# A hybrid decoder layer on Trainium2: HGRN2 level products from 16-bit parts of q and k, with the tile loops written out

**Trace summary.** The page is one execution under the profiler, slowest core; times in us unless marked ns, Lnnn a source line. Parts: engine busy times, 40 slices in busy tenths (PEclk is TensorE's granted clock), DMA queues, the critical chain, the costliest instruction groups (busy, mean ns, idle before and its releaser), DMA issues.

```text
span 1020.0 us, 20141 instructions
## 1 busy us (share of the span) xinstructions
PE 969.3 (95%) x7502; PEld 713.2 (70%) x7502; DVE 585.3 (57%) x1677; ACT 432.8 (42%) x826; POOL 144.2 (14%) x208
## 2 busy tenths in 40 slices
PE   5798978999999999999999999999999999999987
PEld 3466866579666976597758876697669775887554
DVE  3534768546754666357643775466636763477445
ACT  2633669134722374136513571337313651346321
POOL 4000011111120112011301112011201130111112
PEclk9797998999999999999999999999999999999998
DMA  9994202100110011001100011001101010100413
GB/s 312 324 306 143 84 1 93 53 22 1 42 63 0 21 41 63 0 21 41 60 3 21 0 41 63 0 21 41 63 0 41 0 51 1 43 1 25 117 42 111
DMA packets 46591, 60.62 MB, mean 59 GB/s; under 512 B 2749, under 2 KB 40209, under 8 KB 46525
## 3 DMA queue, kind: packets, MB, share of 16 engines
q1 hardware_dynamic: 46524, 59.86, 17.8%
HBM read 48.90 MB, written 10.95 MB: 59 GB/s over the span
## 4 chain that ended last, share of the span: by engine, by line
PE 87%; DVE 6%; SPq 2%; issue 2%; DMA 1%; ACT 1%; DVEq 0%; ACTq 0%
PE ring L400 64%; PE lev L474 7%; PE aux L517 3%; PE okv L501 2%; PE lev L479 1%; PE okv L503 1%; PE okv L502 1%; SPq L332 1%; PE lev L472 1%; DMA work<-in_ada_w_dram 1%; DVE stat L1146 1%; PE aux L451 1%; PE okv L821 1%; PE aux L487 1%; DVE gbs L1210 1%
## 5 line engine op out<-in xcount | busy, mean ns | idle before, releaser
L400 PE MATMUL ring<-hnh,wih 128*128 128x256 bf16 (+1 forms) x1152 | 291.8, 264 | 3.3 <-DVE wil L1295 3.1
L400 PE MATMUL ring<-hnl,wih 128*128 128x256 f16 (+1 forms) x1152 | 291.7, 264 | 0.0
L400 PE MATMUL ring<-hnh,wil 128*128 128x256 bf16 (+1 forms) x1152 | 291.7, 264 | 0.0
L400 PE MATMUL ring<-woh,work 128*128 128x512 f16 x512 | 162.3, 379 | 0.0
L400 PEld LDWEIGHTS ring<-hnh,wih 128*128 128x128 f16 x1152 | 112.8, 100 | 15.5 <-issue 3.5
L1180 DVE TENSOR_TENSOR qq<-qq,gg 128x256 f32<-128x256 f32 x96 | 40.7, 424 | 143.5 <-PE lev L474 104.6
L400 PEld LDWEIGHTS ring<-hnl,wih 128*128 128x128 f16 x1152 | 110.8, 98 | 13.1
L400 PEld LDWEIGHTS ring<-hnh,wil 128*128 128x128 bf16 x1152 | 110.8, 98 | 12.7
L400 PE MATMUL ring<-wih,hnh 128*128 128x512 f16 (+1 forms) x264 | 100.1, 379 | 0.3 <-ACT kk L861 0.3
L400 PE MATMUL ring<-wih,hnl 128*128 128x512 f16 (+1 forms) x264 | 100.0, 379 | 0.0
L400 PE MATMUL ring<-wil,hnh 128*128 128x512 bf16 (+1 forms) x264 | 100.0, 379 | 0.0
(11 more groups left out here) (317 smaller groups left out, 1582.9 us busy)
## 6 DMA issues: line engine op xcount, KB each, us to landing
xin<-in_x_prompt_dram SPq DMA_DIRECT2D x16, 512.0 KB, 3.4
work<-in_x_prompt_dram SPq DMA_DIRECT2D x16, 512.0 KB, 4.1
out_dram<-work SPq DMA_DIRECT2D x16, 512.0 KB, 2.6
work<-in_ada_w_dram SPq DMA_DIRECT2D x5, 1024.0 KB, 11.4
wol<-in_w_in_dram SPq DMA_DIRECT2D x5, 1024.0 KB, 8.4
woh<-in_ada_w_dram SPq DMA_DIRECT2D x4, 1024.0 KB, 13.1
woh<-in_w_in_dram SPq DMA_DIRECT2D x4, 1024.0 KB, 10.8
work<-in_w_out_dram SPq DMA_DIRECT2D x4, 1024.0 KB, 5.1
```

Source lines behind the costliest of these rows:

```text
L400: last = mm(out, a(k), b(k), start=start and k == ks[0] and j == 0, stop=stop and k == ks[-1] and j == 2)
```

**Timings so far.**

- three executions, median: 1019.97 us
- the profiled execution: 1021.77 us
- its span: 1020.0 us
- mean granted TensorE clock: 0.978
- TensorE busy / weight loads: 969.3 us / 713.2 us
- VectorE / ScalarE / GpSimd busy: 585.3 / 432.8 / 144.2 us
- DMA, mean over the span: 59 GB/s

**Reference program.**

```python
f = lbh + (1.0 - lbh) * jax.nn.sigmoid(frh)
logf = jnp.log(jnp.maximum(f, F_MIN))
k = (1.0 - lbh) * jax.nn.sigmoid(-frh)
...
b = jnp.cumsum(gc, axis=1)
diff = b[:, :, None] - b[:, None, :]
dec = jnp.where(mask, jnp.exp(jnp.where(mask, diff, 0.0)), 0.0)
A = jnp.einsum('bthk,btshk,bshk->bhts', qc, dec, kc)
o = (jnp.einsum('bhts,bshv->bthv', A, vc)
     + jnp.einsum('bthk,bhkv->bthv', qc * jnp.exp(b), S))
```

**Modification.** Four new tensors hold q and k in two 16-bit parts each. Level 0 stays in f32. Before each of the levels 1 to 7, ScalarE copies the changed half of q and of k to the high parts, VectorE subtracts them from qq and kk to get the rests, and TensorE forms the level by `split3`, with 128x128 weights and 64 columns at all levels; L479's smaller products for levels 6 and 7 are gone. `take` updates q and k without waiting for the running level, which no longer reads them, and waits for it before the gate product and the masked copy. Level 0 moves ahead of the second half of IV (first pair) and of XA (second pair). The loops over bodies 1 to 6 are Python loops, so all bodies are written out.

```diff
@@ tensors @@
+        qh, ql = sb("qh", [P, 2 * T], BF16), sb("ql", [P, 2 * T], F16)
+        kh, kl = sb("kh", [P, 2 * T], F16), sb("kl", [P, 2 * T], BF16)
@@ the loops: sp, pe, act, dve, pool @@
-            with pe.Fori(1, BODIES - 1) as n:
+            for n in range(1, BODIES - 1):
@@ level, TensorE @@
-                elif l == 1:
-                    pe.wait_ge(q_f.sem, q_f.at(n, p + 1))
                 else:
-                    pe.wait_ge(q_upd.sem, q_upd.at(n, LEVELS * p + l - 1))
-                    pe.wait_ge(k_upd.sem, k_upd.at(n, LEVELS * p + l - 1))
-                m = 1 << (l - 1) if l else 0
+                    pe.wait_ge(q_lo.sem, q_lo.at(n, LEVELS * p + l))
+                    pe.wait_ge(k_lo.sem, k_lo.at(n, LEVELS * p + l))
                 for hc in range(4):
...
+                        odd = lambda t: blocks(t[:, cols], 1 << (l - 1))[:, :, 1, :]
+                        last = split3(lev[i % 2][:, P // 2 * hc:P // 2 * hc + P // 2], lambda k: kh[:, cols], lambda k: kl[:, cols],
+                                      lambda k: odd(qh), lambda k: odd(ql), (0,), True, True)
@@ body, TensorE @@
                 project_rows(ring[0], IV, 0, 0)
+                level(n, 0, 0)
                 project_rows(ring[0], IV, 0, 1).then_inc(iv_ps.sem, 1)
-                level(n, 0, 0)
...
                 project(ring[0], XA, 0)
-                project(ring[0], XA, 1).then_inc(xa_ps.sem, 1)
...
                 level(n, 1, 0)
+                project(ring[0], XA, 1).then_inc(xa_ps.sem, 1)
@@ ScalarE @@
+            def q_head(n, p, l):
+
+                act.wait_ge(lev_ps.sem, lev_ps.at(n, (LEVELS + 1) * p + l + 1))
+                if l == 0:
+                    act.wait_ge(q_f.sem, q_f.at(n, p + 1))
+                    A(qh[:, :], qq[:, :], ACT.Copy).then_inc(q_hi.sem, 1)
+                else:
+                    act.wait_ge(q_upd.sem, q_upd.at(n, LEVELS * p + l))
+                    odd = lambda t: blocks(t[:, :], 1 << (l - 1))[:, :, 1, :]
+                    A(odd(qh), odd(qq), ACT.Copy).then_inc(q_hi.sem, 1)
+
+            def k_head(n, p, l):
+                if l == 0:
+                    act.wait_ge(k_ok.sem, k_ok.at(n, 2 * p + 2))
+                    act.wait_ge(lev_ps.sem, lev_ps.at(n, (LEVELS + 1) * p))
+                    A(kh[:, :], kk[:, :], ACT.Copy).then_inc(k_hi.sem, 1)
+                else:
+                    act.wait_ge(lev_ps.sem, lev_ps.at(n, (LEVELS + 1) * p + l + 1))
+                    act.wait_ge(k_upd.sem, k_upd.at(n, LEVELS * p + l))
+                    even = lambda t: blocks(t[:, :], 1 << (l - 1))[:, :, 0, :]
+                    A(even(kh), even(kk), ACT.Copy).then_inc(k_hi.sem, 1)
@@ body, ScalarE, first pair @@
+                k_head(n, 0, 0)
                 q_out(n, 0)
                 weights("wi", 4)
+                q_head(n, 0, 0)
                 for t in range(NT):
                     act.wait_ge(iv_ps.sem, iv_ps.at(n, t + 1))
                     A(vv[:, t, :], ring[t][:, :], ACT.Copy).then_inc(v_sb.sem, 1)
                     if t == 0:
                         weights("wi", 5)
+                        heads(n, 0, 1)
+                heads(n, 0, 2)
+                heads(n, 0, 3)
                 for t in range(NT):
+                    heads(n, 0, 4 + 2 * t)
                     act.wait_ge(gb_ps.sem, gb_ps.at(n, t + 1))
                     A(gbs[:, t, :], ring[t][:, :], ACT.Silu).then_inc(gb_sil.sem, 1)
+                    if t == 0:
+                        heads(n, 0, 5)
@@ body, ScalarE, second pair @@
+                k_head(n, 1, 0)
                 q_out(n, 1)
...
+                q_head(n, 1, 0)
                 xa_out(n, 0)
                 weights("wi", 11)
+                heads(n, 1, 1)
+                heads(n, 1, 2)
                 ga_out(n, 0)
+                heads(n, 1, 3)
                 gates_out(n, 0)
+                heads(n, 1, 4)
                 xa_out(n, 1)
                 decay(n, 0)
+                heads(n, 1, 5)
                 root(n, 0)
+                heads(n, 1, 6)
                 ga_out(n, 1)
@@ take, VectorE @@
-                dve.wait_ge(lev_ps.sem, lev_ps.at(n, i + 1))
                 if l == 0:
+                    dve.wait_ge(lev_ps.sem, lev_ps.at(n, i + 1))
...
+                    dve.wait_ge(k_hi.sem, k_hi.at(n, LEVELS * p + 1))
+                    V.tensor_tensor(kl[:, :], kk[:, :], kh[:, :], ALU.subtract).then_inc(k_lo.sem, 1)
+                    dve.wait_ge(q_hi.sem, q_hi.at(n, LEVELS * p + 1))
+                    V.tensor_tensor(ql[:, :], qq[:, :], qh[:, :], ALU.subtract).then_inc(q_lo.sem, 1)
                     return
-                dve.wait_ge(amask.sem, amask.at(n, i))
...
+                dve.wait_ge(q_lo.sem, q_lo.at(n, j))
+                dve.wait_ge(k_lo.sem, k_lo.at(n, j))
...
+                V.tensor_tensor(odd(qq), odd(qq), g[:, :, 0:1].to_broadcast([P, nb, m]), ALU.mult).then_inc(q_upd.sem, 1)
+                V.tensor_tensor(even(kk), even(kk), g[:, :, 1:2].to_broadcast([P, nb, m]), ALU.mult).then_inc(k_upd.sem, 1)
                 o = goff(2 * m)
+                dve.wait_ge(lev_ps.sem, lev_ps.at(n, i + 1))
+                dve.wait_ge(amask.sem, amask.at(n, i))
...
                 V.copy_predicated(a[:, :, :, 1, :], msk, x).then_inc(amask.sem, 1)
+                if l < LEVELS:
+                    dve.wait_ge(q_hi.sem, q_hi.at(n, j + 1))
+                    V.tensor_tensor(odd(ql), odd(qq), odd(qh), ALU.subtract).then_inc(q_lo.sem, 1)
+                    dve.wait_ge(k_hi.sem, k_hi.at(n, j + 1))
+                    V.tensor_tensor(even(kl), even(kk), even(kh), ALU.subtract).then_inc(k_lo.sem, 1)
```

More of the change, by code:

```diff
@@ L188, in build @@
         q_upd, k_upd, g_upd = (Signal(s, 2 * LEVELS) for s in ("q_upd", "k_upd", "g_upd"))
+        q_hi, q_lo, k_hi, k_lo = (Signal(s, 2 * LEVELS) for s in ("q_hi", "q_lo", "k_hi", "k_lo"))
         s_upd, newt_u, yb_ok = Signal("s_upd", 8), Signal("newt_u", 2 * NEWTON), Signal("yb_ok", 8)
@@ L348, in _ @@
                 load_x(2, t)
-            with sp.Fori(1, BODIES - 2) as n:
+            for n in range(1, BODIES - 2):
                 residual(n - 1, 0)
@@ L462, in level @@
                     pe.wait_ge(k_ok.sem, k_ok.at(n, 2 * p + 2))
-                elif l == 1:
-                    pe.wait_ge(q_f.sem, q_f.at(n, p + 1))
-                else:
-                    pe.wait_ge(q_upd.sem, q_upd.at(n, LEVELS * p + l - 1))
-                    pe.wait_ge(k_upd.sem, k_upd.at(n, LEVELS * p + l - 1))
-                m = 1 << (l - 1) if l else 0
+                else:
+                    pe.wait_ge(q_lo.sem, q_lo.at(n, LEVELS * p + l))
+                    pe.wait_ge(k_lo.sem, k_lo.at(n, LEVELS * p + l))
                 for hc in range(4):
-                    q, k = qq[:, P * hc:P * hc + P], kk[:, P * hc:P * hc + P]
+                    cols = slice(P * hc, P * hc + P)
                     if l == 0:
[L472 to L475, removed]
-                    else:
[L477 to L480, removed]
+                        last = mm(lev[i % 2][:, cols], kk[:, cols], qq[:, cols], start=True, stop=True)
+                    else:
+                        odd = lambda t: blocks(t[:, cols], 1 << (l - 1))[:, :, 1, :]
+                        last = split3(lev[i % 2][:, P // 2 * hc:P // 2 * hc + P // 2], lambda k: kh[:, cols], lambda k: kl[:, cols],
+                                      lambda k: odd(qh), lambda k: odd(ql), (0,), True, True)
                 last.then_inc(lev_ps.sem, 1)
@@ L865, in q_out, with heads @@
                 A(qq[:, :], ring[1][:, :], ACT.Copy).then_inc(q_sb.sem, 1)
+            def q_head(n, p, l):
[17 more added lines that the diff above has]
+                    A(even(kh), even(kk), ACT.Copy).then_inc(k_hi.sem, 1)
+            def heads(n, p, l):
+                q_head(n, p, l)
+                k_head(n, p, l)
             def squares_m(n, j):
@@ L1067, in _ @@
             body(0, True, False)
-            with act.Fori(1, BODIES - 1) as n:
+            for n in range(1, BODIES - 1):
                 body(n, False, False)
@@ L1178, in take @@
                 g = products(m)
-                qo, ke = blocks(qq[:, :], m)[:, :, 1, :], blocks(kk[:, :], m)[:, :, 0, :]
-                V.tensor_tensor(qo, qo, g[:, :, 0:1].to_broadcast([P, nb, m]), ALU.mult).then_inc(q_upd.sem, 1)
-                V.tensor_tensor(ke, ke, g[:, :, 1:2].to_broadcast([P, nb, m]), ALU.mult).then_inc(k_upd.sem, 1)
+                odd = lambda t: blocks(t[:, :], m)[:, :, 1, :]
+                even = lambda t: blocks(t[:, :], m)[:, :, 0, :]
+                V.tensor_tensor(odd(qq), odd(qq), g[:, :, 0:1].to_broadcast([P, nb, m]), ALU.mult).then_inc(q_upd.sem, 1)
+                V.tensor_tensor(even(kk), even(kk), g[:, :, 1:2].to_broadcast([P, nb, m]), ALU.mult).then_inc(k_upd.sem, 1)
                 o = goff(2 * m)
+                dve.wait_ge(lev_ps.sem, lev_ps.at(n, i + 1))
+                dve.wait_ge(amask.sem, amask.at(n, i))
```

(4 more changed lines are left out.)

**Forecast.** TensorE, busy 969.3 of 1020.0 us, was taken as the bound. Gains of 2.26 us in each of bodies 1 to 6 (13.6), 2.4 in the last and 0 in the first made 16 us: 1004, range 978 to 1018.

**Effect.** Faster: a run takes 2.4% less time than it did.

The kernel after takes 995.86 us (median of 4 executions, 994.6 to 996.84), the kernel before 1020.5 beside it: a ratio of 0.9755 [0.9741, 0.977], 24.6 us faster. The forecast was 1004 (978 to 1018). Sign and range were right, and the gain was half as large again as the 16 us forecast.

The account below looks back on a forecast made before the run.

Parts of the forecast that it names:

- The price of a level: On TensorE, a level becomes twelve 16-bit 64-column products of 29.2 ns, 0.35 us, where levels 1 to 5 took 0.84.
- Rival 3: TensorE's 64-column products run at about 81 ns, limited by weight loads: 22 us more, 1042 us; chance 0.05.
- The first pair: First pair of heads in a body: no TensorE waits between levels, so all 2.96 us saved stay.
- The second pair: Second pair of heads: TensorE waits for VectorE and ScalarE between levels, losing 0.6 us instead of gaining 2.85.
- ScalarE's copy: High-part copies on ScalarE, between levels: 0.49 us long, 0.41 apart; six on the chain.
- The queue that was forecast: ScalarE, second pair: sigmoid's table (1.28 us) and four gate sigmoids (1.46) stand behind level 3's high parts, delaying level 4's.
- Rival 1: Second pair's levels don't wait, through shorter copies or waits drawn too late: 973.5 us; chance 0.14.
- rival 4: Second pair's chain is longer, taking 2 to 2.5 us more of every body: 1018 to 1022 us; chance 0.12.
- the boundary between bodies: Body's end: VectorE's tail starts 1.9 us later, GpSimd's square ends about 0.7 later, so L451 starts 0.7 later.
- Of the loops nothing else is credited: Writing out loops removes VectorE's 1.85 us loop-start pause, helping level 0's timing; no other gain was counted.
- Bodies 0 and 1: First body: 2 us gained in its first pair, 2 lost in its second, sum 0; body 1 gains 2.26.
- Rival 2: Longer waits before second-pair levels 4 to 6 halve TensorE's clock: 31 us added, 1035 us; chance 0.07.

Follow-up runs that it names:

- run 7: Kernel after, with the next x's norm moved ahead of the second pair's forget gate and take 1's two products ahead of the convolution: 980.43 us, ratio 0.9617.
- run 1: Kernel before, with the loops of all five engines written out and nothing else changed: 1013.56 us, ratio 0.9944.
- run 2: Kernel before, with VectorE's loop alone written out: 1011.58 us, ratio 0.9924.
- run 3: Kernel after, with one added 128x4 VectorE step ahead of the norm of the heads in the second pair: 1002.0 us, ratio 0.9832.
- run 5: Kernel after, with TensorE's hardware loop alone put back: 1007.68 us, ratio 0.9896.
- run 6: Kernel after, with the next x's norm on VectorE moved from behind take 2 to ahead of the second pair's forget gate: 983.72 us, ratio 0.9651.
- Run 9: Kernel after, with level 0 put back behind the second half of IV and of XA: 1014.75 us, ratio 0.9948.
- run 4: Kernel after, with the hardware loops of all five engines put back: 1008.4 us, ratio 0.991.

**Why the prediction came out as it did.**

**The price of a level held.** The estimate was 29.2 ns a product and 0.35 us a level, from the earlier trace rows; it is 30 ns and 0.36. The skipping pattern of the moving operand costs such a product nothing: level 7, whose 64 columns stand in a row, takes 0.35 us. Rival 3 fell with it. The Trainium skill, page "TensorE: Matmul & The Clock Gate", section "Back-to-back issue gap", states a sustained 81 ns for weight load and product at 128 columns. No product of this kernel has that shape; by its neighbours, 30 ns at 64 and 109 ns at 256, or 0.41 ns a column, it would be an estimated 56 ns, so the traces speak against the 81, and the measurement decides.

**The first pair held.** -2.92 us against -2.96, without a wait between levels in the steady bodies.

**The second pair held in its mechanism and was off in a size.** It was to lose 0.6 us and loses nothing. The waits before levels 2 and 5 were forecast as 1.1 and 0.6 to 1.4 and are 0.95 and 1.09; level 4 was 0.4 and is 0.23; level 6 was to be the late one, with waits of 3.4 us up to there, and they come to 0.95 + 0.23 + 1.09 + 0.29 = 2.6. One term that was mis-sized is ScalarE's copy, taken as 0.49 us long and 0.41 apart from the earlier trace rows. ScalarE's timeline after, the copies behind take 3 and the first one behind take 4:

```profile
351.56 0.42 ACT L873 ACTIVATE qh<-qq 128x256 bf16<-128x256 f32 x1 [3.23 <-DVE qq L1226]
351.90 0.42 ACT L884 ACTIVATE kh<-kk 128x256 f16<-128x256 f32 x1
352.33 1.28 ACT L936 ACT_TABLE_LOAD   x1
353.63 0.84 ACT L936 ACTIVATE rr<-aux,par 128x256 f32<-128x256 f32 x2
...
355.07 0.43 ACT L873 ACTIVATE qh<-qq 128x256 bf16<-128x256 f32 x1
```

They are 0.42 long and 0.34 apart. With six copies on the chain, as the forecast counted them, 0.07 us each makes 0.4 of the 0.8 us that the waits are short of 3.4; the rest wasn't taken apart. The queue that was forecast stands there: behind the copies of level 3 come the sigmoid's table and four sigmoids, 2.7 us, and level 4's copy after them. As forecast, VectorE's next step falls beside GpSimd's product, as those of the earlier trace rows did:

```profile
355.27 1.27 POOL L1679 TENSOR_TENSOR ii<-ii,xc 128x512 f32<-128x512 f32 x1 [15.81 <-ACT ii L941]
```

```profile
355.53 1.29 DVE L1239 TENSOR_TENSOR ql<-qq,qh 128x256 f16<-128x256 f32 x1 [1.29 <-ACT qh L873]
```

Rival 1 (no waits, 973.5) and rival 4 (longer copies, 1018 to 1022) fell with these rows. An order of instructions that comes near rival 1 exists, though: run 7 has it, at 980.4, with one wait of 0.33 us left.

**The step that failed** is the boundary between bodies, with the sentence "Of the loops nothing else is credited". Counted from the second pair's start, L451 was to start 0.70 us later (0.58 of it from the second pair) and starts 1.08 earlier, 1.78 off. I had looked at TensorE's loop start and at the 1.85 us pause at VectorE's L1261, and saw that neither was on the chain. The pause that was on it, 0.29 us inside the norm, is one row in VectorE's timeline, and I priced the collision with GpSimd's square as fixed ("ends about 0.7 us later") instead of asking which of the two comes first. Both halves of that step were wrong. The square wasn't later: it starts 47.27 us behind the second pair's start, where it was 47.39, so 0.82 us of the error is a delay that didn't come. And L451 starts 1.33 us behind the square's start instead of 2.29, the other 0.96: the collision is gone. Runs 1 and 2 show that VectorE's own loop causes it in the kernel before, run 3 that a step of 0.2 us brings it back: 1.07 and 0.98 us a body. By the second table the errors are 0.04 us the other way in the first pair, 0.62 in the second and 1.16 at the end, 1.74 us a body; five bodies make 8.7 us, the surplus over 16.

**Bodies 0 and 1, and the clock.** The forecast had 0 for body 0, and it is 0.6 longer in this trace. That says little: in run 5's trace, where the same instructions run up to there, the first mark stands at 168.72 us, not at 170.30. Body 1 gained 2.2 where its neighbours gained 4.0. Windows of the kernel after, body 0 and the start of body 1 (columns as in the earlier trace rows), then the last of them in run 6:

```profile
144.00:150.00 6.00, 1.65 (x23) 1.35 (x22) 5.72 (x14) 5.91 (x12) 0.86 (x2) 0.98 0.01 3
150.00:156.00 6.00, 2.69 (x8) 1.79 (x9) 5.77 (x14) 5.94 (x13) 0.00 (x0) 0.50 0.00 1
...
170.00:174.00 4.00, 3.70 (x19) 3.14 (x20) 3.97 (x8) 3.67 (x6) 0.00 (x0) 0.57 0.13 43
```

```profile
170.00:174.00 4.00, 4.00 (x40) 3.58 (x38) 3.48 (x8) 3.97 (x8) 0.00 (x0) 1.00 0.00 0
```

After a stretch where TensorE was busy for 1.65 of 6 us it goes on at 0.50, that is 1.2 GHz. At 170 us, behind the 2.35 us wait for the norm, it is at 0.57; before, it was at 1.00 in that stretch and the transposes took 1.09 us, not 1.97. But this isn't what body 1 lacks. In run 6 the clock is 1.00 there, and body 1 is 2.33 us longer than body 2 all the same (106.08 and 103.75), as in the kernel after (107.75 and 105.42). In both, level 1 of the first pair starts 16.94 us behind the mark, 2.1 later than in body 2. VectorE is the later one there: until 177.3 us, 7 us behind the mark, it still makes low parts of the output weights:

```profile
176.13 1.22 DVE L1373 TENSOR_TENSOR wol<-work,woh 128x1024 bf16<-128x1024 f32 x1
```

The low parts of q and k that level 1 needs come behind this work, group A's steps and take 0. What TensorE lost at the lower clock it would have waited for them: run 6 has waits of 0.33, 0.90 and 0.31 us there, the kernel after one of 0.30. So that body 1 came out at the forecast's -2.26 is luck, 1.6 us less gained in its first part than its neighbours gain, against 0.8 us gained at its end.

Rival 2, the lower clock, came about in body 0 and at the start of body 1 only. In bodies 2 to 6 rival 2 didn't hold: the clock is 1.00 from 184 to 910 us, with waits of 1.1 us behind half projections of 2.6. Run 9 shows how near it was, with 2.54 us of wait in one place, and that its price was set too high: the fall cost nothing there, where the helpers' chain was the later one, and 1.9 us a body in run 5.

**The loops as a part of the change.** By the ratios of runs 4 and 5 the change with TensorE's loop kept brings 9 to 11 us instead of 25. So by the medians writing the loops out was worth more than half of the result here, and only 0.6% by itself (run 1). With all loops kept the time is still in the forecast's range (run 4), but the gain is 9 us by the ratio and not 16: the forecast's sum needed the loops written out, because of a pause on TensorE that it didn't know of.

**What to carry to other kernels.**

When a shorter step on the bound engine comes with more work for its helpers, lay out the helpers' queues up to the next step before counting a gain: here half of the shortened products gained nothing until two pieces of unrelated VectorE work were moved away from between them, and the first of these moves was worth nothing while the products were long. Read the timeline of a critical chain row by row for collisions of VectorE and GpSimd that hang on a few tenths of a us; a step of 0.16 us in the wrong place cost 1.0 us a body. And try each engine's hardware loop by itself: in these two kernels it paused at different places.

**What was not expected of the hardware.**

The hardware loops here cost pauses at places that the program doesn't show. VectorE paused 0.29 us in mid-chain and 1.76 to 2.08 us at its loop's start, TensorE 1.8 to 2.1 us at its own in the kernel after with loops, and none in the kernel before. Written out, none of these appear, though the queues of instructions carry 1.29 MB in the kernel after against 0.76 in the kernel before.

Body 0 isn't steady: its end stands at 169.7 us before and at 163.4 in the trace of run 1, where the same instructions run up to there; the steady bodies of either trace agree within 0.03 us. The clock is one thing in which the two differ. The earlier trace rows have it at 0.50 behind a window in which TensorE was busy for 1.28 of 3 us. In run 1 it is busy for 1.21 us of the same window, and the clock stays:

```profile
87.00:90.00 3.00, 1.21 (x11) 0.90 (x10) 2.74 (x5) 1.76 (x2) 0.00 (x0) 1.00 0.01 3
90.00:93.00 3.00, 2.21 (x20) 2.05 (x20) 1.23 (x3) 0.74 (x4) 0.00 (x0) 1.00 0.00 0
```

So the same code, with a gap of about the same size in TensorE's work, loses its clock in one execution and keeps it in another; over 80 to 100 us the clock is 0.75 in the trace of before and 1.00 in that of run 1.
